# Summing gathered expert rows on TensorE one at a time instead of in pairs

### Which function is being tuned?

```python
def blk(xb):                      # 128 tokens
    q = (xb @ w_pq).reshape(PEER_BLOCK, PEER_HEADS, 2, half)
    ...                           # per token and head: the 16 best of 16384 experts, and their softmax g
    u = jnp.take(u_tab, expert, axis=0)
    v = jnp.take(v_tab, expert, axis=0)
    a = jax.nn.gelu(jnp.einsum('td,thkd->thk', xb, u), approximate=False) * g
    return jnp.einsum('thk,thkd->td', a, v)
```

### What does the change do?

The v sums are issued for one row in each step, with one wait for that row's gather, instead of for two rows in every second step. The order of matmuls was (half 0: row, row + 1; half 1: row, row + 1) and becomes (half 0, half 1) of a single row; `v_used` is still raised once a row. VectorE's and ScalarE's steps of a tile's end move one step earlier.

```diff
-            def two_sums(row):
-
-                pair = row // PAIR
+            def sums_of(row):
+
+                pair, at = divmod(row, PAIR)
                 n = row // P
+                g, i8 = at % 4, at // 4
                 w.wait_ge("spread_done", pair + 1)
                 if row % P == 0:
                     w.wait_ge("f_read", n)
                     w.wait_ge("row_done", 8)
-                for r in (row, row + 1):
-                    pe.wait_ge(v_in[r % VR], 16 * (r // VR + 1))
+                pe.wait_ge(v_in[row % VR], 16 * (row // VR + 1))
                 for half in range(2):
-                    for r in (row, row + 1):
-                        at = r % PAIR
-                        g, i8 = at % 4, at // 4
-                        opens = r % P < 4
-                        m = mm(bank(half)[32 * g:32 * g + 32, :], spread[:, pair % 2, 8 * g + i8, :],
-                               vr[:, r % VR, half * BW:(half + 1) * BW], opens, True)
-                        if half:
-                            m.then_inc(s["v_used"], 1)
+                    m = mm(bank(half)[32 * g:32 * g + 32, :], spread[:, pair % 2, 8 * g + i8, :],
+                           vr[:, row % VR, half * BW:(half + 1) * BW], row % P < 4, True)
+                m.then_inc(s["v_used"], 1)
...
-                if 0 <= row < P * COUNT[l] and row % 2 == 1:
-                    two_sums(P * FIRST[l] + row - 1)
+                if 0 <= row < P * COUNT[l]:
+                    sums_of(P * FIRST[l] + row)
...
-                if i % PH == 2 and i > PH and k == 6:
+                if i % PH == 2 and i > PH and k == 5:
                     w.wait_ge("var_e", FIRST[l] + i // PH)
...
-                if i % PH == 2 and i > PH and 4 <= k <= 9:
-                    ends(j // PH - 1, k)
+                if i % PH == 2 and i > PH and 3 <= k <= 8:
+                    ends(j // PH - 1, k + 1)
```

### What did one profiled run look like?

How to read it: one execution, slowest core, us unless ns; L and a number is a source line. 1 busy time by engine, 2 the same in 40 slices (tenths; PEclk the granted TensorE clock), 3 DMA queues, 4 the chain that set the end, 5 groups by cost and what they waited for, 6 DMA issues and landing times.

```text
span 5176.0 us, 47460 instructions
## 1 busy us (share of the span) xinstructions
PE 3824.4 (74%) x15312; PEld 1709.4 (33%) x15312; DVE 2791.6 (54%) x7071; ACT 866.8 (17%) x1954; POOL 2779.3 (54%) x2575
## 2 busy tenths in 40 slices
PE   7767788885886787688666759587867866876555
PEld 4543333431432342243223214445323323421111
DVE  1156454746755665675645622126467556656662
ACT  1211111311311221131101100213112212210100
POOL 0026523756756765775755640004567557657775
PEclk9878899998998898899778989586989988998787
DMA  6679976999999999999999972066999999999998
GB/s 209 220 265 369 402 261 241 372 409 408 391 388 408 391 379 406 395 384 409 407 409 392 404 282 87 33 245 211 408 406 384 382 410 399 381 409 407 399 408 314
DMA packets 509655, 1796.82 MB, mean 347 GB/s; under 512 B 56288, under 2 KB 71904, under 8 KB 509152
## 3 DMA queue, kind: packets, MB, share of 16 engines
q0 software_dynamic: 368640, 1342.34, 66.8%
q1 hardware_dynamic: 122336, 438.34, 22.2%
q10 hardware_dynamic: 18432, 13.11, 0.8%
HBM read 1778.36 MB, written 15.20 MB: 347 GB/s over the span
## 4 chain that ended last, share of the span: by engine, by line
DMA 38%; PE 36%; issue 10%; POOL 7%; DVE 6%; ACT 2%; SPq 0%; POOLq 0%; DVEq 0%
PE ps L568 33%; DMA vr<-in_v_tab,idxT 30%; DMA ur<-in_u_tab,idx 5%; POOL ur L530 4%; POOL vr L541 3%; PE ps L571 3%; DMA wring<-in_w_mod 2%; DVE ur L1463 1%; DVE mx L1357 1%; ACT arena L1064 1%; DVE mx L1355 1%; ACT arena L983 1%; ACT arena L1067 0%; DMA wring<-in_w_out 0%; DVE ps L1352 0%
## 5 line engine op out<-in xcount | busy, mean ns | idle before, releaser
L568 PE MATMUL ps<-vr,spread 128*32 128x512 f32 x5120 | 1526.0, 727 | 975.1 <-DMA vr<-in_v_tab,idxT 926.8
L1463 DVE CUSTOM_DVE_ANT_0 ur<-ur,hn 128x1024 f32<-128x1024 f32 x1280 | 1564.3, 1222 | 1183.2 <-DMA ur<-in_u_tab,idx 1180.3
L530 POOL DMA_INDIRECT ur<-in_u_tab,idx x1280 | 1383.3, 1081 | 1273.2 <-DVE idx L1546 742.9
L541 POOL DMA_INDIRECT vr<-in_v_tab,idxT x1280 | 1392.3, 1088 | 1103.6 <-PE ps L568 492.4
L568 PE MATMUL ps<-wring,arena 128*128 128x512 f32 x2272 | 1042.0, 607 | 13.6 <-ACT arena L983 9.4
L568 PEld LDWEIGHTS ps<-vr,spread 128*32 128x32 f32 x5120 | 312.1, 122 | 1869.4 <-issue 1865.4
L568 PEld LDWEIGHTS ps<-wring,arena 128*128 128x128 f32 x2272 | 426.0, 194 | 550.7 <-issue 522.9
L568 PE MATMUL ps<-wring,hT 128*128 128x256 f32 x1280 | 339.5, 413 | 7.4 <-ACT hT L983 6.0
L571 PE MATMUL ps<-ident,arena 128*128 128x128 f32 x1000 | 188.2, 334 | 188.1 <-DVE arena L1381 103.2
L568 PEld LDWEIGHTS ps<-wring,hT 128*128 128x128 f32 x1280 | 251.1, 206 | 157.2 <-issue 115.5
L571 PEld LDWEIGHTS ps<-ident,arena 128*128 128x128 f32 x1000 | 144.5, 170 | 282.5 <-DVE arena L1381 140.7
(11 more groups left out here) (158 smaller groups left out, 2686.3 us busy)
## 6 DMA issues: line engine op xcount, KB each, us to landing
wring<-in_w_gb SPq DMA_DIRECT2D x360, 512.0 KB, 7.8
wring<-in_w_pq SPq DMA_DIRECT2D x160, 512.0 KB, 8.0
wring<-in_w_mod SPq DMA_DIRECT2D x96, 512.0 KB, 7.2
wring<-in_w_out SPq DMA_DIRECT2D x80, 512.0 KB, 7.6
wring<-in_w_qkv SPq DMA_DIRECT2D x64, 512.0 KB, 6.7
ur<-in_u_tab,idx POOLq DMA_INDIRECT x1280, 8.2
vr<-in_v_tab,idxT POOLq DMA_INDIRECT x1280, 8.3
wring<-in_w_conv SPq DMA_DIRECT2D x36, 512.0 KB, 3.6
```

The source lines that it names most:

```text
L530: nc.gpsimd.indirect_dma_start(ur[:, row % UR, :], None, u_rows, bass.IndirectOffsetOnAxis(ap=idx[:, at:at + 1], axis=0)).then_inc(u_in[ro ...
L541: nc.gpsimd.indirect_dma_start(vr[:, row % VR, :], None, v_rows, bass.IndirectOffsetOnAxis(ap=idxT[:, pair % 3, i:i + 1], axis=0)).then_in ...
L568: return nc.tensor.matmul(o, lhsT, rhs, start=first, stop=last, skip_group_check=True)
L1463: v.tensor_tensor_reduce(u, u, hn[:], 1.0, 0.0, ALU.mult, ALU.add, dots[:, j % 2, k:k + 1]).then_inc(s["dots_done"], 1)
```

### How long did it take before?

| what | value |
|---|---|
| median of 3 runs | 5172.78 us (5172.71 to 5173.66) |
| profiled execution | 5177.72 us, span 5176.0 us |
| granted TensorE clock, mean | 0.86 |
| busy share of the span | PE 74%, PEld 33%, DVE 54%, ACT 17%, POOL 54% |
| DMA | 1796.82 MB, mean 347 GB/s |
| v sums on PE | 5120 instructions, 1526.0 us busy |
| chain that ended last | DMA 38%, PE 36%, issue 10%, POOL 7%, DVE 6% |

### What did the forecast say?

The prediction took DMA as full in gather-only parts and TensorE as becoming the bound beside token mixing. It summed 5173 + 168 (mixing stretches) + 25 (tile 0's projections) to about 5365 us, range 5260 to 5540 us.

### Faster or slower?

The edit cost 0.97% of the run time.

The changed kernel takes 5229.27 us (median of 5 runs, 5220.1 to 5232.24) against 5173.66 us before in the same session: ratio 1.0097, 95% interval 1.0079 to 1.0116. A difference under 2% is called the same here, and the forecast gave that 0.06. The profiled execution took 5225.99 us, span 5224.2 us.

A forecast was written before the change was run, and what follows sets the result against it.

The forecast's parts named there:

- the same: Whole kernel: no slowdown or gain large enough to count; chance 0.06, against slower 0.88 and faster 0.06.
- the earlier tile end: End of a tile: moving it one step earlier is worth a few us at most.
- the overlap of the two rows is lost: TensorE's v sums: a row's four instructions share one 32-column group, so a row costs about 1.8 us instead of 1.06.
- 25 us forecast: Projections beside tile 0, where TensorE is busy too: may add about 25 us, for some 35 rows.
- 168 us for eight stretches: Mixing stretches of 8 of the 10 tiles: each 262 us stretch grows by about 8%, 168 us in all.
- 108% of a stretch: Mixing windows: 23.7 us more on top of TensorE's 84.4 of 100 us gives 108, over the window.
- extra price of a row: TensorE in the mixing windows: 0.74 us more for each of 32 rows, 23.7 us in all.
- The clock: TensorE's v sums: a row priced at about 1.8 us at this clock; holding full clock appears only in the no-slowdown case.
- The strongest case against the forecast: TensorE holds full clock, gather waits absorb the rest, DMA sets the pace: about 5165 us; same was given 0.06.
- Early release of a v buffer: v buffers given back earlier: gives nothing where DMA is full.
- Gather-only stretches: Steps of a tile that only gather: keep the DMA's pace, with TensorE needing 39 of 50 us.

### Why the change costs 1%, and what the prediction had wrong

The main cause: a row's four matmuls all go to one 32-column group of the array and run one after the other, 1.90 us, where two rows of different groups issued together took 1.91 us for both. That adds 685.5 us of TensorE time (1526.0 to 2211.5 us). Only 48 us of this reach the span, because TensorE's idle time, most of it waits for gathers, fell by 577.6 us. The cause is shown by putting the two halves of a row into different groups, with everything else as changed: a row then takes 1.05 us, the v sums 1561.5 us and the kernel 5137.12 us, 0.8% less than the kernel before. Waiting for each gather by itself and the earlier tile end, both kept in that run, are therefore not the cause.

1. *Slower, because the overlap of the two rows is lost, and in the mixing stretches and beside tile 0's projections.* Right in the mechanism and in the place. Of the loss, 64.6 us lie in the eight mixing stretches (a tile's 84 steps that also hold the next tile's mixing) and 19.5 us in tile 0's other 44 steps, beside projections. The 25 us forecast for the latter are near, but partly by luck: TensorE's busy time there grew by 30.0 us (246.71 to 276.66), more than forecast, and some 10 of them filled idle time, which the forecast did not count on. With single rows only where there is neither mixing, nor tile 0's projections, nor a drain, the kernel took 5172.59 us, level with before.
2. *The loss was put at 168 us for eight stretches, 21 us each; it is 64.6 us, 8 on average.* This is the step that failed, and it is a size: the forecast overfilled TensorE, to 108% of a stretch. The extra price of a row was taken as 1.8 us alone less 1.06 us in a pair, 0.74 us, and TensorE's filling before as 84.4 us of 100, from two windows. Over a whole stretch (tile 3) a row costs 92.04 / 84 = 1.10 us before and 136.49 / 84 = 1.63 us after, so 0.53 us: about 30% of that stretch's rows still met another row and shared its time. And TensorE was 82% busy there (244.58 of 298.53 us). 84 rows at 0.53 us are 44 us; 244.6 + 44 is 289 us, 97% of the old length, and not 108%; 287.06 us was measured. The work fits into the old length. Still the stretch grew by 10 us, to 308.77 us. Waits for gathers fell from 35.7 to 4.8 us and had no more to give; of the 21.7 us that TensorE was still idle, 15.8 were waits for VectorE and ScalarE between its products. The length of a stretch was put too low (262 us; the eight average 293 us before), which alone would have made the loss larger.
3. *The clock.* The forecast left TensorE's other work as it was, at the clock of before. The time at the lower clock (1.2 GHz) fell from about 1449 to 616 us, and the mean of one v instruction from 727 to 619 ns. In the other products no saving shows: they are busy for 2368.2 us before and 2384.4 us after. The strongest case against the forecast was that a full clock and the waits for gathers take up all of the added work. Those waits fell by 555 us against 685.5 us of added work, so it was right for most of it, but not for all.
4. *Early release of a v buffer gives nothing where DMA is full.* Right for gather-only steps: with single rows there and pairs elsewhere they took 1110.0 us over nine tiles, against 1110.6 us with pairs throughout. What the forecast left out is the drain behind each layer (its last v sums, after the last dot product), where DMA is not full (296 GB/s at the end, against 409 in gather-only steps): there single rows saved 6.0 and 9.6 us.
5. *Gather-only stretches (a tile's other 44 steps) keep their pace.* They became 22.0 us shorter over nine tiles. In the tile looked at, about 2 MB of transfers had moved into the longer mixing stretch ahead; that this explains all nine is inferred, not tested.

Sum over the profiled spans: 64.6 (mixing stretches) + 1.9 (the same steps of the two tiles without mixing) + 19.5 (tile 0's other steps) - 22.0 (gather-only steps) - 6.0 (between the layers) - 9.6 (the end) = 48.4 us, of 48.2 us. What the time would have been without the rise of the clock was not tried, and neither was moving the tile's end alone; a kernel with that move, with single rows only in the gather-only steps, stayed level with before.

### What carries over to other kernels?

Before splitting matmuls that use a narrow slice of the array, see in the timeline whether they run beside a neighbour, and if the grain must be finer, spread one unit's own pieces over different slices. To price added work, compare it with the idle time of the engine over the whole stretch, not over the busiest window, and let the clock rise in the estimate if it stands at half for a good part of the time. Look at drains separately: a buffer ring that is deep enough while other traffic fills the DMA may be too shallow when one stream is left (here giving buffers back one at a time shortened the drain by 9.6 us; a deeper ring was not tried).

### What did the runs show of the hardware?

Two 32-column groups work side by side in either program order that was run: eight 512-column instructions took 1.91 us alternating, 1.92 us with the rows one behind the other, and four of one row 1.05 us over two groups against 1.90 us in one. The Trainium skill, "TensorEngine Tiling (Array Packing)", section "Key Properties", says that different tiles can execute weight loads and matmuls in parallel; these numbers agree. The instructions did not start in program order: where two single rows of the changed kernel stood one behind the other, the second row's first instruction started at 1861.054 us, 0.01 us after the first row's first (1861.041 us), and the other six, three of them ahead of it in the program, from 1861.494 us on.

A busier TensorE got a better clock: in tile 3's gather-only steps it was granted 0.78 when busy 78.96 of 129.16 us, and 0.99 when busy 97.38 of 124.82 us.
